# First-block modulations in eighths with the weights moving, convolution taps read from PSUM, and the step-size chain in six parts

**Profiler page.** One profiled execution on the slowest core, in us unless ns is written; L12 is line 12 of the kernel. 1 busy time (PEld: TensorE's weight loads), 2 busy tenths in 40 slices (PEclk: granted clock), 3 DMA queues, 4 the chain that ended last, 5 costly groups with the idle time before them and its releaser, 6 DMA issues.

```text
span 3681.3 us, 59191 instructions
## 1 busy us (share of the span) xinstructions
PE 3512.7 (95%) x25280; PEld 3298.5 (90%) x25280; DVE 2462.0 (67%) x3130; ACT 1541.1 (42%) x2089; POOL 172.7 (5%) x328
## 2 busy tenths in 40 slices
PE   8969889899999999999999989999997899999999
PEld 7857768689999989999999977888886899999999
DVE  6666766737677776677778566777688566545554
ACT  2233435433433344433344443555545444334443
POOL 0000000000000000000000000000000000000000
PEclk8879999999999999999999999999999999999999
DMA  8522223358888767777777547555554487565555
GB/s 304 200 69 75 81 75 107 114 182 274 273 280 278 250 227 267 264 256 248 247 244 258 174 138 257 172 182 170 180 188 142 139 272 259 186 187 188 186 185 175
DMA packets 201430, 731.94 MB, mean 199 GB/s; under 512 B 22352, under 2 KB 22608, under 8 KB 200656
## 3 DMA queue, kind: packets, MB, share of 16 engines
q1 hardware_dynamic: 153792, 551.20, 43.5%
q0 software_dynamic: 46656, 171.99, 14.6%
q10 hardware_dynamic: 720, 4.98, 0.3%
HBM read 725.98 MB, written 2.10 MB: 198 GB/s over the span
## 4 chain that ended last, share of the span: by engine, by line
PE 82%; DVE 12%; ACT 4%; issue 2%; DMA 0%; SPq 0%; ACTq 0%; DVEq 0%
PE ps L849 81%; DVE t L1675 4%; DVE wlo L1738 2%; ACT whi L1325 1%; DVE t L1929 1%; DVE hT L1675 1%; DMA t<-in_w_ada_s 0%; DVE t L2196 0%; PE ps L1012 0%; DVE res L1675 0%; ACT t L1388 0%; DVE t L2234 0%; ACT t L1344 0%; DVE t L1832 0%; DVE hT L1726 0%
## 5 line engine op out<-in xcount | busy, mean ns | idle before, releaser
L849 PE MATMUL ps<-hT,whi 128*128 128x256 f32 (+1 forms) x11360 | 2218.2, 295 | 0.0
L849 PEld LDWEIGHTS ps<-hT,whi 128*128 128x128 f32 x11360 | 1808.6, 191 | 60.4 <-issue 4.8
L849 PE MATMUL ps<-hT,wlo 128*128 128x256 f32 (+1 forms) x5680 | 1716.4, 302 | 41.5 <-DVE wlo L1738 21.0
L1738 DVE TENSOR_TENSOR wlo<-raw,whi 128x1024 fp32r<-128x1024 f32 (+1 forms) x990 | 1189.9, 1206 | 842.4 <-ACT whi L1325 840.6
L1325 ACT ACTIVATE whi<-raw 128x1024 fp32r<-128x1024 f32 (+1 forms) x990 | 1026.8, 1041 | 977.4 <-PE ps L849 972.9
L849 PEld LDWEIGHTS ps<-hT,wlo 128*128 128x128 f32 x5680 | 1083.1, 191 | 86.4 <-issue 40.3
L849 PE MATMUL ps<-t,whi 128*128 128x256 f32 x3136 | 564.4, 283 | 0.0
L1675 DVE SCALAR_TENSOR_TENSOR t<-t,misc 128x1024 f32<-128x1024 f32 x426 | 535.3, 1278 | 25.4 <-DMA t<-in_w_mod 13.7
L849 PEld LDWEIGHTS ps<-t,whi 128*128 128x128 f32 x3136 | 486.3, 190 | 0.4
L849 PE MATMUL ps<-t,wlo 128*128 128x256 f32 x1568 | 447.2, 285 | 4.9 <-DVE wlo L1738 4.9
L849 PEld LDWEIGHTS ps<-t,wlo 128*128 128x128 f32 x1568 | 298.8, 191 | 5.9 <-DVE wlo L1738 3.6
(11 more groups left out here) (206 smaller groups left out, 1721.4 us busy)
## 6 DMA issues: line engine op xcount, KB each, us to landing
raw<-in_w_in_s SPq DMA_DIRECT2D x250, 512.0 KB, 4.7
t<-in_w_mod POOLq DMA_DIRECT2D x192, 512.0 KB, 4.6
raw<-in_w_ffn_gu SPq DMA_DIRECT2D x176, 512.0 KB, 5.0
raw<-in_w_gu SPq DMA_DIRECT2D x176, 512.0 KB, 4.2
t<-in_w_ada POOLq DMA_DIRECT2D x128, 512.0 KB, 5.0
t<-in_w_ada_s SPq DMA_DIRECT2D x64, 512.0 KB, 5.2
raw<-in_w_out SPq DMA_DIRECT2D x64, 512.0 KB, 4.4
raw<-in_w_ffn_down SPq DMA_DIRECT2D x64, 512.0 KB, 4.2
```

What stands on the lines that cost most here:

```text
L849: return e.matmul(o, l, r, start=start, stop=stop)
L1738: tt(lo[:, 0:n], S.buf("raw", p)[:, 0:n], hi[:, 0:n].bitcast(F32), ALU.subtract).then_inc(*up("lo", p))
```

**Timings so far.**

| | before |
|---|---|
| time, median of 3 (us) | 3688.84 (3687.12 to 3689.99) |
| profiled execution (us) | 3683.25, span 3681.3 |
| PE busy | 3512.7 (95%) |
| DVE busy | 2462.0 (67%) |
| ACT busy | 1541.1 (42%) |
| chain that ended last | PE 82%, DVE 12%, ACT 4%, issue 2% |
| DMA | 731.94 MB, mean 199 GB/s |

**Reference program.**

```
mod   = silu(c) @ w_ada + b_ada                 # six vectors of 2048, also for c_ctx
h     = rmsnorm(x, norm_mix_w) * (1 + scale) + shift       # both streams
p     = h @ w_in                                # 3072 columns [x|B|C], 64 of dt, then z, pool, fourier, gates
xbc   = silu(dwconv5(p[:, :3072]) + conv_b)     # depthwise, 5 taps along the tokens
dt    = softplus(p[:, 3072:3136] + dt_bias)
state = chunked scan of (x * dt, B, C), forward and backward
```

**Change tried.**

- `w_ada` comes in eighths of 8 pieces; each piece holds two row blocks of 512 columns. On PE the weights are now the moving operand (512 columns) and the two columns of silu(c) are stationary, so the result is two rows of 512. DVE works on halves of 512. The accumulators are added by two matmuls with a selector; ACT copies the two rows to SBUF, and four PE transposes turn them back.
- The six early product tiles are fed in eight steps of two row blocks in place of four steps of four.
- DVE reads the five taps from PSUM; ACT's copy and the padded buffer go. There are four result buffers in place of one `Cs` and two `xcv`. ACT in place of DVE copies B.
- Silu is a beat of its own, 6 row blocks into the next tile, and the transposes come at 14 in place of 10.
- The dt evacuation follows convolution tile 21, and its chain is cut in six parts, spread between the products that follow.

```diff
 def on_pe(c, k):
-    return k % 2 == 0 or k == 15 if c == 0 else k in (1, 4, 7, 10, 14, 15)
+    return k in ((1, 4, 7), (0, 3, 5, 7))[c % 2 == 0]
 # startup(): four quarters become eight eighths
-    for c in range(1, 5):
-        k = iter(range(KT if c < 4 else 0))
+    for c in range(1, 9):
+        k = iter(range(8 if c < 8 else 0))
         load(2)
-        s.add("ada_mv", c - 1)
+        s.add("ada_tr", c - 1)
+        dense(2 if c > 1 else 0)
+        load(2)
+        s.add("ada_h", c - 1)
+        dense(2 if c > 1 else 0)
+        load(2)
 ...
-            dense(3)
+            dense(6)
 # schedule()
-            s.posts.append(lambda i=i: s.add("xtok", 4 * g + i))
+            s.posts.append((6, lambda i=i: s.add("silu", 4 * g + i)))
+            s.posts.append((14, lambda i=i: s.add("xtok", 4 * g + i)))
     def dt():
-        s.add("dt")
-        for _ in range(5):
+        yield from segments(s, 6, "dt")
+        for _ in range(2):
             yield
         yield from segments(s, 3, "dt")
     startup(s)
-    s.add("ev_dt", s.tiles["dt", 0])
-    s.jobs.append(dt())
-    s.pace[0] = 3.6
     s.add("ev_conv", s.tiles["conv", 16])
     s.add("ev_conv", s.tiles["conv", 17])
     for g, m in enumerate((18, 19, 0, None)):
-        s.posts.append(lambda g=g: s.add("btok", g))
+        s.posts.append((5, lambda g=g: s.add("silu", 16 + g)))
+        s.posts.append((14, lambda g=g: s.add("btok", g)))
         conv(20 + g)
+        s.posts.append((1, lambda g=g: s.add("silu", 20 + g)))
         if m is not None:
             s.add("ev_conv", s.tiles["conv", m])
+        if g == 1:
+            s.add("ev_dt", s.tiles["dt", 0])
+            s.jobs.append(dt())
+            s.pace[0] = 3.6
 # PE
         def ada(c, k):
-            for i in range(8):
-                ins = mm(bank.t[:, 2 * i:2 * i + 2], b[:, i * P:(i + 1) * P], c2[:, k, :], False, False)
+            for i in range(2):
+                ins = mm(bank.t[0:2, :], c2[:, 2 * k + i, :], b[:, i * 512:(i + 1) * 512], first and i == 0, False)
         def ada_sum(c):
             for v in range(2):
-                for i in range(8):
-                    ins = mm(ps[:, 2 * i + v:2 * i + v + 1], accm[c % 2][v][:, i * P:(i + 1) * P], ones[:, 0:1], False, ...)
+                ins = mm(ps[0:2, :], sel[:, v, :], accm[c % 2][v], False, v == 1)
+        def ada_tr(c):
+            turn(lambda i: ps[:, 2 * i:2 * i + 2], lambda i: rows[c % 2][0:2, i * P:(i + 1) * P], 4, ident[0:2, 0:2])
 # ACT
+        def ada_sum(c):
+            fn(rows[c % 2][0:2, :], banks[3 + c % 2].t[0:2, :], ACT.Copy)
-        def ev_conv(t):
-            fn(u[:, 0:ns, 2:2 + T], S.buf("ps", t)..., ACT.Copy)
-            fn(dst, S.buf("c", m)[:, 0:ns, :], ACT.Silu, bias=sm("conv_b", m, 1))
+        def silu(m):
+            fn(CT[:, m - 20:m - 19, :] if m >= 20 else c, c, ACT.Silu, bias=sm("conv_b", m, 1))
+            if 16 <= m < 20:
+                fn(BT[:, m - 16:m - 15, :], c[:, 1:2, :], ACT.Copy)
 # DVE
         def ev_conv(t):
-            ts(c, u[:, 0:ns, 0:T], sm("conv_w", m * 5, 1), None, ALU.mult)
-            for j in range(1, 5):
-                ins = stt(c, u[:, 0:ns, j:j + T], sm("conv_w", m * 5 + j, 1), c, ALU.mult, ALU.add)
+            u = S.buf("ps", t)[:, 0:ns * T].rearrange("p (s n) -> p s n", s=ns)
+            ts(c, u, sm("conv_w", m * 5 + 2, 1), None, ALU.mult)
+            for j in (0, 1, 3, 4):
+                ins = stt(c[:, :, i], u[:, :, o], sm("conv_w", m * 5 + j, 1), c[:, :, i], ALU.mult, ALU.add)
+            S.free("ps", t, by=("conv_v", m))
```

More of the change, by code:

```diff
@@ L95, in flowed @@
     def flowed(self, n, post):
-        while post and self.posts:
-            self.posts.pop(0)()
+        while post and self.posts and post >= self.posts[0][0]:
+            self.posts.pop(0)[1]()
         for i, go in enumerate((self.step, self.tick)):
@@ L112, in cut, with lin @@
         return out
-    def lin(self, kind, idx, srcs, n, width=P, ntok=1, post=10):
+    def lin(self, kind, idx, srcs, n, width=P, ntok=1):
         t = self.tiles[kind, idx] = Tile(kind, idx, n, sum(WIDTH[s[0]] // width for s in srcs), self.lins)
@@ L124, in lin @@
                     mark = len(self.beats)
-                    self.flowed(cost, g >= post)
+                    self.flowed(cost, g)
                     if len(self.beats) > before or k == w // width - 1:
@@ L177, in startup @@
     steps = []
-    for c in range(4):
-        ps = s.cut("w_first", c)
+    for c in range(8):
+        if c % 2 == 0:
+            ps = s.cut("w_first", c // 2)
         for n, t in enumerate(tiles):
-            p, a = ps[n // 2][0], n % 2 * QT
-            steps.append(([("use", p)] if a == 0 else []) + [("mm", t, p, a, a + QT, QT * c, a > 0)])
+            i = c % 2 * len(tiles) + n
+            p, a = ps[i // 4][0], i % 4 * 2
+            steps.append(([("use", p)] if a == 0 else []) + [("mm", t, p, a, a + 2, 2 * c, a == 6)])
             t.last = p
@@ L187, in dense @@
             s.beats.extend(b)
-    for k in range(KT):
+    for k in range(8):
         s.add("ada", 0, k)
[L191 to L196, removed]
+        if k in (2, 4):
+            s.add("rms_in", 1 if k == 2 else 0)
+        if k in (3, 6):
+            s.add("norm_in", 1 if k == 3 else 0)
+        if k > 4:
+            s.add("early", k - 5)
     s.add("ada_sum", 0)
-    for c in range(1, 5):
-        k = iter(range(KT if c < 4 else 0))
+    for c in range(1, 9):
+        k = iter(range(8 if c < 8 else 0))
         def load(n):
@@ L205, in startup @@
         load(2)
-        s.add("ada_mv", c - 1)
-        if c > 1:
-            dense(1)
[L209 to L217, removed]
+        s.add("ada_tr", c - 1)
[4 more added lines that the diff above has]
+        load(2)
+        if c < 8:
+            dense(1)
+            load(2)
             s.add("ada_sum", c)
@@ L242, in group @@
                 conv(4 * g + i)
-            s.posts.append(lambda i=i: s.add("xtok", 4 * g + i))
-        s.posts.append(lambda: s.jobs.append(ssd(g)))
+            s.posts.append((6, lambda i=i: s.add("silu", 4 * g + i)))
+            s.posts.append((14, lambda i=i: s.add("xtok", 4 * g + i)))
+        s.posts.append((14, lambda: s.jobs.append(ssd(g))))
     def dt():
-        s.add("dt")
-        for _ in range(5):
+        yield from segments(s, 6, "dt")
+        for _ in range(2):
             yield
@@ L252, in tokens_of @@
     def tokens_of(n):
-        s.lin("tok", n, [("w_in_t", n, i) for i in range(4)], 512, 512, 2, 2)
+        s.lin("tok", n, [("w_in_t", n, i) for i in range(4)], 512, 512, 2)
     startup(s)
-    s.add("ev_dt", s.tiles["dt", 0])
-    s.jobs.append(dt())
-    s.pace[0] = 3.6
     s.add("ev_conv", s.tiles["conv", 16])
@@ L356, in values @@
         for n in range(2):
-            s.lin("val", (i0, n), [("w_in2_i", n, i) for i in range(4)], 512, 512, 2, 2)
+            s.lin("val", (i0, n), [("w_in2_i", n, i) for i in range(4)], 512, 512, 2)
     values(0)
@@ L385, in schedule @@
         s.lin("kraw", i, [("w_in2_s", 48 + i)], 512)
-    s.lin("vtok", 0, [("w_in2_v", 0), ("w_in2_v", 1)], T, T, 4, 2)
+    s.lin("vtok", 0, [("w_in2_v", 0), ("w_in2_v", 1)], T, T, 4)
     s.finish()
@@ L606, in program @@
     avec = misc[:, 112:144].rearrange("p (v k) -> p v k", v=2)
-    zero16 = misc[:, 144:160]
+    sel = misc[:, 144:148].rearrange("p (v w) -> p v w", v=2)
     scopes, names = [], [0]
@@ L636, in program @@
     cin = carve3(16, T)
-    accm = [[carve(PIECE) for _ in range(2)] for _ in range(2)]
+    accm = [[carve(512) for _ in range(2)] for _ in range(2)]
+    rows = [carve(512) for _ in range(2)]
     start_ring = [Buf(carve(PIECE), f"st{i}") for i in range(NST)]
@@ L642, in program @@
     scope()
-    region = carve(2056)
+    region = carve(2048)
     scope()
@@ L657, in program @@
     ysb = carve3(2, 512)
-    Us = Buf(region[:, 0:520].rearrange("p (s n) -> p s n", s=2), None, f0)
-    Cs = Buf(region[:, 520:1032].rearrange("p (s n) -> p s n", s=2), None, f0)
-    xcv = [Buf(region[:, 1032 + 512 * i:1544 + 512 * i], None, f0) for i in range(2)]
+    xcv = [Buf(region[:, 512 * i:512 * i + 512], None, f0) for i in range(4)]
     pvl = region[:, 0:2048].rearrange("p (k n) -> p k n", k=2)
@@ L865, in ada @@
             bank, b = banks[3 + c % 2], S.buf("ada", c, k)
[L866 to L872, removed]
-            for i in range(8):
-                ins = mm(bank.t[:, 2 * i:2 * i + 2], b[:, i * P:(i + 1) * P], c2[:, k, :], False, False)
+            S.claim(bank, "adaps", c)
+            S.free("adaps", c, by=("mod_v", "mv_first", c))
+            first = k == min(i for i in range(8) if on_pe(c, i))
+            g.wait_ge(*S.freed("adaps", c), *at("init_v", "c2"), *at(S.sem("ada", c, k), "ada", c, k))
+            for i in range(2):
+                ins = mm(bank.t[0:2, :], c2[:, 2 * k + i, :], b[:, i * 512:(i + 1) * 512], first and i == 0, False)
             ins.then_inc(*up("ada_pe", c, k))
         def ada_sum(c):
```

(106 more changed lines are left out.)

**Outcome.** The edit saved 1.1% of the run time.

The changed kernel takes 3646.68 us (median of 4 runs, 3642.63 to 3653.53) where the kernel before takes 3687.98 us (4 runs, 3681.02 to 3689.99): 41.3 us less, ratio 0.9893 with a 95% interval of 0.9873 to 0.9913.

The account below looks back on a forecast made before the run. The prediction saw PE and DVE taking turns in the startup, then DVE's taps and splits as the bound once the dt wait went; 14 + 24 - 3 + 2 = 37 us off 3689 gave 3652 us, between 3634 and 3674.

Parts of the forecast that it names:

- 24 less 3: Stretch from 198 to 273 us: 24 us off; dt work landing between 273 and 400 us and slower PSUM reads give back 3.
- dropping ACT's copy shortens each convolution chain, and later transposes let PE pass: Stretch from 198 to 273 us: shorter convolution chains and PE passing, inside the 24 us taken off, without a size of its own.
- 2 us for the scan: In the scan, behind the first 400 us: 2 us off.
- 9.6 us of PE's waits for silu: Waits for silu, counted in the stretch from 198 to 273 us: 9.6 us.
- one 20.8 us wait of PE: Stretch from 198 to 273 us: wait on the dt chain's end, nearly all to go with dt behind tile 21, in parts.
- The startup term: Startup, to 198 us: wide matmuls with moving weights, cheaper sums, a steadier clock and a shorter tail; 14 us off.
- The tail: End of the startup: products after the last h, 13.2 us of PE, become about half; the surest gain.
- PE's clock did hold better: Startup: with wide matmuls in place of narrow ones, PE's clock falls less often; no size given.
- the 10 forecast: Startup: fixed cost of DVE's halves, some 10 us more in all, hidden where DVE waits for PE.
- The 3 us to be given back: Between 273 and 400 us: dt work landing there and slower PSUM reads cost about 3 us.

**Why the prediction was right in total and wrong in its parts.**

The forecast was 3652 us, 37 us off, and 41.3 us came off. The total held by luck: its terms missed in opposite directions. Three points mark the stages in one trace of each kernel: the end of the startup's products on PE, the norm of the first head group (behind the convolution tiles and dt), and the end of the scan. By them the startup gave 8.1 us where the forecast took 14, the first stretch behind it 22.1 us where it took 24 less 3, but from another cause, and the scan 10.6 us where it took 2.

**The main cause was hardly in the sum.** The largest part of the gain is the convolution path, and in it silu taken out of ACT's way. With the convolution path alone changed the kernel takes 3660.5 us against 3692.3, and by the traces 21.5 us come off in the two stretches. In the kernel before, ACT evacuated a convolution tile and then stood in front of silu until DVE had done the five taps; the high parts of the next weights stood behind it. In the first stretch ACT so waits 51.7 us for the taps, DVE 22.0 us for the high parts and PE 10.2 us for the low parts; with the convolution path alone changed it is 29.9, 10.0 and 4.4 us. That it is silu's place, and not the copy that went as well, two kernels show. With silu put back behind the evacuation, and all else as changed, the kernel takes 3677.3 us in place of 3646.7, some 30 us more, with waits of 75.7, 27.1 and 16.6 us, against 28.2, 9.0 and 5.8. With ACT's copy put back and silu left where the change has it, the kernel takes 3644.8 us: the copy cost nothing. The 30 us are no share of the 41.3: they are more than the 21.5 us of the whole convolution path by the traces, and ACT waits longer in that kernel than it did before the change (75.7 against 51.7 us). The forecast had this stage only as "dropping ACT's copy shortens each convolution chain, and later transposes let PE pass", inside a term for another cause, and 2 us for the scan, where the convolution path alone gave 8.7 us. It also counted 9.6 us of PE's waits for silu to the stretch from 198 to 273 us. None of them lies there (3.3 us come later in the first stretch, 6.3 in the scan), and they are 9.6 us after the change too: silu's price was paid through the weight splits.

**The dt chain was mis-sized.** The forecast took 24 us off for the stretch behind the startup, most of it from one 20.8 us wait of PE on the end of the chain that computes the step size. The stretch up to the first head group's norm did get 22.1 us shorter, but the chain moved alone shortens it by 8.4 us and the convolution path alone by 12.8 us. By the medians the chain alone gives 15.3 us (3677.1 against 3692.3), and putting it back in front costs the changed kernel 13.0 us (3659.7 against 3646.7): less than 20.8 by every account. The chain's wait vanished as forecast; in the same window PE's wait for the low weight parts rose from 9.6 to 17.9 us. The step that failed is taking a wait's length for its worth, with the next wait, on the same DVE and ACT, unpriced.

**The startup term is not settled.** The forecast took 14 us. Alone the startup change measured 3679.0 us against 3692.3, with an interval of 0.18% to 0.49%, which is 7 to 18 us and holds the 14; on top of the convolution path it brought 0.8 us by the medians (3659.7 against 3660.5). By the traces the startup products end at 195.0 us in place of 203.1, 8.1 us earlier, and that point scatters by 6 us between kernels with the same startup. What the traces show is where the gain sits. The tail, the products behind the last h, did become half as forecast (9.5 us against 18.4; the forecast took the startup to end at 198 us and saw 13.2 us of it). PE's clock did hold better (0.95 against 0.82 up to 185 us), and up to the end of the startup products PE was busy 23.7 us less (159.2 against 182.9). But 15.6 us of that went into idle time, and the last h comes at 185.5 us, not earlier than before (184.7). The multiply-adds in halves cost DVE 8.5 us more (94.2 against 85.7, with the first multiply of each sum), near the 10 forecast. What the forecast did not price is the hand-over between PE, ACT and DVE, now paid eight times in place of four: DVE's idle time in front of the small additions of the modulations rose from 17.1 to 29.2 us. That this is what held h back is read from these rows; no run varied the number of parts.

**The 3 us to be given back** by dt landing later and by PSUM reads did not show. The later part of the first stretch, where dt landed, took 132.4 us (from 246 us) against 135.6 (from 273 us). The first tap of a tile grew from 484 to 746 ns when its source moved to PSUM, and the other four stayed (752 and 747 ns); on 20 wide tiles that is 5.2 us of DVE (20 x 0.262) without a price: with the copy put back DVE is busy 5.1 us less in the two stretches, and the kernel is no faster. The Trainium skill, VectorE: DVE Perf Modes, section "Why PSUM operands drop a tier", says that any PSUM operand caps float32 work at the 1x mode. The trace agrees: the first tap, which has one tensor source, got slower, and the others, which have two, took the same time from SBUF already.

**What stays open.** The silu step put later came with four result buffers (three do as well, with the copy put back) and with transposes moved from 10 to 14 row blocks; neither was tried by itself, nor was silu deferred alone in the kernel before. The 30 us are what silu's place is worth in the changed kernel.

**What to carry to other kernels.**

A step that waits, in an engine's in-order program, charges its wait to everything behind it: put the dependent step some beats later and let independent work (here the weight splits) go in front; it needs a buffer for each result that is still waiting. The length of a wait is not what its removal brings: here 20.8 us of PE's wait were worth 8 to 15 us, and 13.9 us of DVE's waits for copies were worth nothing that could be measured. Read which wait comes next on the engines that feed the slowest one. Cutting a pipeline finer raises the number of hand-overs, so price one round trip before choosing the grain.

**What the runs showed of the hardware.**

Five taps read straight from PSUM and five taps from an SBUF copy come out the same in time here (3646.7 and 3644.8 us), although the copies take ACT time and the PSUM source slows the first tap. With float32 products of 512 moving columns against two stationary ones, PE's mean clock up to 185 us was 0.94 to 0.96 of the higher level (2.4 GHz) in all five kernels that have them. With narrow two-column products it was 0.80 to 0.82 in all three; in 40 to 60 us of the kernel before it was 0.73 although the trace shows PE busy with narrow products, sums and squares for 19.2 of 20 us, and in 60 to 80 us it was 0.59, near the lower level (1.2 GHz). The wide products do not hold the clock by themselves: it was 0.66 in 40 to 60 us of the changed kernel, where PE was busy 7.6 of 20 us.
